# A stick-breaking attention stage: the negated sigmoid written over its scores in PSUM and scanned there

**Trace summary.** The page is one execution under the profiler, slowest core; times in us unless marked ns, Lnnn a source line. Parts: engine busy times, 40 slices in busy tenths (PEclk is TensorE's granted clock), DMA queues, the critical chain, the costliest instruction groups (busy, mean ns, idle before and its releaser), DMA issues.

```text
span 967.0 us, 11701 instructions; the slowest of 8 cores (959.1 to 967.0 us)
## 1 busy us (share of the span) xinstructions
PE 912.4 (94%) x4052; PEld 672.9 (70%) x4052; DVE 659.4 (68%) x533; ACT 485.7 (50%) x502; POOL 140.2 (15%) x83
## 2 busy tenths in 40 slices
PE   4999999999999999999889899999999998699997
PEld 2788888888888888666666666766667655466774
DVE  6644433444434456866699478899998878788996
ACT  3422212222212223555646368778777656477775
POOL 5200000000000016145489010000000016000000
PEclk9999999999999999999899699999999999699999
DMA  8533222232222232723435889999999999299993
GB/s 270 188 99 119 87 87 87 93 114 99 87 90 84 98 121 88 237 99 121 148 107 139 206 232 339 343 343 335 339 340 343 338 339 278 38 320 342 343 334 124
DMA packets 31721, 191.93 MB, mean 198 GB/s; under 512 B 5760, under 2 KB 6080, under 8 KB 10032
## 3 DMA queue, kind: packets, MB, share of 16 engines
q1 hardware_dynamic: 24992, 179.06, 54.8%
q0 software_dynamic: 2624, 9.33, 3.8%
q10 hardware_dynamic: 4048, 2.80, 1.1%
HBM read 189.87 MB, written 1.30 MB: 198 GB/s over the span
## 4 chain that ended last, share of the span: by engine, by line
PE 70%; DVE 11%; DMA 8%; issue 4%; ACT 3%; POOL 2%; ACTq 1%; DVEq 0%; POOLq 0%; SPq 0%
PE ps L530 42%; PE ps L603 23%; DVE w_lo L1312 5%; DMA w_raw<-weights 4%; DMA page<-cache_k,index 3%; ACT w_hi L934 2%; PE ps L614 2%; POOL page L1789 2%; DMA x<-xt 1%; DVE y_raw L1675 1%; DVE sg_p L1441 1%; PE ps L710 1%; PE ps L728 1%; PE ps L805 0%; DVE sg_m L1435 0%
## 5 line engine op out<-in xcount | busy, mean ns | idle before, releaser
L1312 DVE TENSOR_TENSOR w_lo<-w_raw,w_hi 128x2048 fp32r<-128x2048 f32 x107 | 244.2, 2291 | 61.2 <-ACT w_hi L934 60.4
L934 ACT ACTIVATE w_hi<-w_raw 128x2048 fp32r<-128x2048 f32 x107 | 204.0, 1911 | 118.5 <-PE ps L530 81.1
L530 PE MATMUL ps<-h_hi,w_hi 128*128 128x512 f32 x480 | 194.7, 406 | 13.5 <-DVE h_lo L1318 12.7
L530 PE MATMUL ps<-h_hi,w_lo 128*128 128x512 f32 x480 | 191.8, 400 | 0.0
L530 PE MATMUL ps<-h_lo,w_hi 128*128 128x512 f32 x480 | 191.6, 399 | 0.0
L1312 DVE TENSOR_TENSOR w_lo<-w_more,w_hi 128x2048 fp32r<-128x2048 f32 x57 | 129.7, 2288 | 16.2 <-ACT w_hi L934 15.4
L603 PE MATMUL ps<-w_hi,n_hi 128*96 128x512 f32 x312 | 124.6, 399 | 9.5 <-DVE n_lo L1550 5.8
L934 ACT ACTIVATE w_hi<-w_more 128x2048 fp32r<-128x2048 f32 x57 | 108.9, 1915 | 29.3 <-PE ps L603 23.0
L603 PE MATMUL ps<-w_hi,n_lo 128*96 128x512 f32 x312 | 123.1, 395 | 0.0
L603 PE MATMUL ps<-w_lo,n_hi 128*96 128x512 f32 x312 | 122.5, 393 | 0.0
L530 PEld LDWEIGHTS ps<-h_hi,w_hi 128*128 128x128 f32 x480 | 91.5, 191 | 39.1 <-issue 18.5
(11 more groups left out here) (212 smaller groups left out, 1139.5 us busy)
## 6 DMA issues: line engine op xcount, KB each, us to landing
w_raw<-weights SPq DMA_DIRECT2D x109, 1024.0 KB, 12.8
w_more<-weights SPq DMA_DIRECT2D x60, 1024.0 KB, 16.6
x<-xt ACTq DMA_DIRECT2D x4, 512.0 KB, 9.3
w_raw<-weights SPq DMA_DIRECT2D x2, 512.0 KB, 7.1
con<-consts SPq DMA_DIRECT2D x1, 384.0 KB, 10.1
out_y<-x_tok SPq DMA_DIRECT2D x2, 192.0 KB, 2.1
out_k<-k_t ACTq DMA_DIRECT2D x1, 256.0 KB, 3.0
s_conv<-state POOLq DMA_DIRECT2D x1, 240.0 KB, 6.9
```

The source lines that it names most:

```text
L530: ins = pe.matmul(slot(o), wt[:, pair_slot(u), w], mv[:, k, 0:SEQ], start=first and n == 0, stop=last and n == 2)
L934: act.activation(w_hi[:, n % SPLIT, :], raw(u), ACT.Copy).then_inc(split_hi, 1)
L1312: dve.tensor_tensor(w_lo[:, n % SPLIT, :], raw(SPLITS[n]), w_hi[:, n % SPLIT, :].bitcast(F32), ALU.subtract).then_inc(split_lo, 1)
```

**Starting point.**

| | before |
|---|---|
| three timed runs, us | 971.64, 980.17, 986.94 (median 980.17) |
| profiled execution, us | 968.9 |
| its span (slowest core), us | 967.0 |
| spans of the 8 cores, us | 959.1 to 967.0 |
| busy PE, DVE, ACT, POOL, us | 912.4, 659.4, 485.7, 140.2 |

**Task.**

```python
z = jnp.einsum('bqhd,bkhd->bhqk', q, k) * scale + bias[None, :, None, None]
mask = k_pos[None, :] < q_pos[:, None]
log_not = jnp.where(mask, jax.nn.log_sigmoid(-z), 0.0)
after = lax.cumsum(log_not, axis=3, reverse=True) - log_not
a = jnp.where(mask, jnp.exp(jax.nn.log_sigmoid(z) + after), 0.0)
out = jnp.einsum('bhqk,bkhd->bqhd', a, v)          # 16 heads of 64
```

**Modification.** The sigmoid of -z no longer goes to `sg_m` in SBUF; it is written over the scores in their PSUM bank, after the sigmoid of z, with a wait between the two. VectorE scans it there in place, and reads it there for the weights. The scores of a pair wait for the weights of the pair before last (`w_ok`), where they waited for its sigmoids (`sp_ok`). The order in which keys and values are made (`KV`) and the step lists of TensorE, ScalarE and VectorE are new; the list of ScalarE has two more table loads (11 for 9). The values 0 to 2 are made earlier, the last two pairs of scores before half steps 28 and 29, and the step `sample` next to last.

```diff
-KV = (("k", 0), ("k", 1), ("v", 0), ("k", 2), ("k", 3), ("v", 1), ("k", 4), ("k", 5), ("v", 2), ("k", 6), ("k", 7), ("v", 3),
+KV = (("k", 0), ("k", 1), ("v", 0), ("v", 1), ("k", 2), ("k", 3), ("v", 2), ("k", 4), ("k", 5), ("v", 3), ("k", 6), ("k", 7),
       ("v", 4), ("v", 5), ("v", 6), ("v", 7))
 PE_STEPS = (
...
-    ("half", 27), ("sums", 7), ("scores", 6), ("value_t", 5), ("half", 28), ("turned", 10), ("half", 29),
-    ("turned", 11), ("half", 30), ("out", 5), ("half", 31), ("value_t", 6), ("turned", 12), ("scores", 7),
-    ("sample", 0), ("turned", 13), ("value_t", 7), ("turned", 14), ("out", 6), ("turned", 15), ("out", 7),
+    ("half", 27), ("out", 4), ("scores", 6), ("half", 28), ("value_t", 5), ("turned", 11), ("scores", 7), ("half", 29),
+    ("out", 5), ("turned", 12), ("half", 30), ("value_t", 6), ("turned", 13), ("half", 31), ("out", 6), ("turned", 14),
+    ("value_t", 7), ("turned", 15), ("sample", 0), ("out", 7),
 DVE_STEPS = (
...
-    ("spread", 1), ("page", 3), ("sums", 3), ("out", 0), ("keys", 2), ("keys", 3), ("lo", 4), ("evac", ("v", 1)),
-    ("page", 4), ("product", 2), ("page", 5), ("weights", 2), ("product", 3), ("evac", ("k", 4)), ("weights", 3),
-    ("page", 6), ("evac", ("k", 5)), ("product", 4), ("sums", 4), ("page", 7), ("weights", 4), ("page_bias", 0),
+    ("out", 0), ("spread", 1), ("evac", ("k", 3)), ("page", 3), ("sums", 2), ("lo", 5), ("keys", 2), ("evac", ("v", 2)),
+    ("product", 2), ("page", 4), ("sums", 3), ("weights", 2), ("product", 3), ("page", 5), ("evac", ("k", 4)),
+    ("weights", 3), ("product", 4), ("weights", 4), ("page", 6), ("product", 5), ("weights", 5), ("out", 1),
+    ("page", 7), ("keys", 3), ("page_bias", 0), ("evac", ("k", 5)), ("sums", 4), ("lo", 6), ("page_sums", 0),
...
-        v_tok, q_tok, sg_m, sg_p, zs, ls, sps, runs = stage_memory(
+        v_tok, q_tok, _, sg_p, zs, ls, sps, runs = stage_memory(
...
                 if hp > 1:
-                    pe.wait_ge(sp_ok, 2 * hp - 2)
+                    pe.wait_ge(w_ok, 2 * hp - 2)
...
             def sigmoids(h):
                 act.wait_ge(z_mm, h + 1)
-                if h > 1:
-                    act.wait_ge(w_ok, h - 1)
-                act.activation(sg_m[0:QN, h % 2, :], ps[0:QN, score_bank(h), :], ACT.Sigmoid, scale=-1.0,
-                               bias=minus_bias[0:QN, h:h + 1]).then_inc(sm_ok, 1)
                 if h > 2:
                     act.wait_ge(wt_mm, h - 2)
-                act.activation(sg_p[0:QN, h % 3, :], ps[0:QN, score_bank(h), :], ACT.Sigmoid,
-                               bias=vec[0:QN, COL_BIAS + h:COL_BIAS + h + 1]).then_inc(sp_ok, 1)
+                z = ps[0:QN, score_bank(h), :]
+                act.activation(sg_p[0:QN, h % 3, :], z, ACT.Sigmoid, bias=vec[0:QN, COL_BIAS + h:COL_BIAS + h + 1]).then_inc(sp_ok, 1)
+                act.wait_ge(sp_ok, h + 1)
+                act.activation(z, z, ACT.Sigmoid, scale=-1.0, bias=minus_bias[0:QN, h:h + 1]).then_inc(sm_ok, 1)
...
             def later_product(h):
                 dve.wait_ge(sm_ok, h + 1)
-                row = sg_m[0:QN, h % 2, :][:, ::-1]
+                row = ps[0:QN, score_bank(h), :][:, ::-1]
                 dve.tensor_tensor_scan(row, row, zero_row, 1.0, ALU.mult, ALU.max).then_inc(scan_ok, 1)
...
                 p = sg_p[0:QN, h % 3, 0:SEQ - 1]
-                dve.tensor_tensor(p, p, sg_m[0:QN, h % 2, 1:SEQ], ALU.mult).then_inc(w_ok, 1)
+                dve.tensor_tensor(p, p, ps[0:QN, score_bank(h), 1:SEQ], ALU.mult).then_inc(w_ok, 1)
```

More of the change, by code:

```diff
@@ L132 @@
     ("half", 0), ("half", 1), ("half", 2), ("half", 3), ("query_t", 0), ("sums", 0), ("half", 4), ("spread", 0),
[L133 to L139, removed]
-    ("half", 27), ("sums", 7), ("scores", 6), ("value_t", 5), ("half", 28), ("turned", 10), ("half", 29),
-    ("turned", 11), ("half", 30), ("out", 5), ("half", 31), ("value_t", 6), ("turned", 12), ("scores", 7),
-    ("sample", 0), ("turned", 13), ("value_t", 7), ("turned", 14), ("out", 6), ("turned", 15), ("out", 7),
+    ("scores", 0), ("half", 5), ("sums", 1), ("half", 6), ("value_t", 0), ("half", 7), ("half", 8), ("turned", 0),
+    ("value_t", 1), ("half", 9), ("turned", 1), ("half", 10), ("out", 0), ("half", 11), ("sums", 2), ("scores", 1),
+    ("half", 12), ("half", 13), ("scores", 2), ("value_t", 2), ("sums", 3), ("half", 14), ("half", 15), ("turned", 2),
+    ("half", 16), ("turned", 3), ("half", 17), ("sums", 4), ("out", 1), ("turned", 4), ("turned", 5), ("out", 2),
+    ("scores", 3), ("half", 18), ("half", 19), ("later", 0), ("scores", 4), ("value_t", 3), ("sums", 5), ("half", 20),
+    ("turned", 6), ("half", 21), ("half", 22), ("turned", 7), ("half", 23), ("out", 3), ("scores", 5), ("sums", 6),
+    ("turned", 8), ("half", 24), ("turned", 9), ("half", 25), ("sums", 7), ("half", 26), ("value_t", 4), ("turned", 10),
+    ("half", 27), ("out", 4), ("scores", 6), ("half", 28), ("value_t", 5), ("turned", 11), ("scores", 7), ("half", 29),
+    ("out", 5), ("turned", 12), ("half", 30), ("value_t", 6), ("turned", 13), ("half", 31), ("out", 6), ("turned", 14),
+    ("value_t", 7), ("turned", 15), ("sample", 0), ("out", 7),
 )
@@ L145 @@
     ("hi", 2), ("query_factor", 0), ("square", 0), ("hi", 3), ("query_t", 0), ("key_factor", 0), ("square", 1),
[L146 to L154, removed]
@@ L155 @@
-    ("keys_stored", 0), ("turned", 10), ("sigmoids", 13), ("turned", 11), ("out", 5), ("hi", 10), ("value_t", 6),
-    ("turned", 12), ("sigmoids", 14), ("sigmoids", 15), ("sampled", 0), ("turned", 13), ("value_t", 7), ("out", 6),
-    ("turned", 14), ("turned", 15), ("out", 7),
+    ("table", 1), ("sigmoids", 0), ("sigmoids", 1), ("table", 0), ("key_factor", 1), ("value_t", 0), ("hi", 4),
+    ("turned", 0), ("value_t", 1), ("turned", 1), ("square", 2), ("out", 0), ("hi", 5), ("square", 3),
+    ("key_factor", 2), ("table", 1), ("sigmoids", 2), ("sigmoids", 3), ("value_t", 2), ("sigmoids", 4), ("table", 0),
@@ new lines @@
+    ("key_factor", 3), ("hi", 6), ("turned", 2), ("square", 4), ("table", 1), ("sigmoids", 5), ("turned", 3),
+    ("out", 1), ("turned", 4), ("turned", 5), ("table", 0), ("softplus", 0), ("out", 2), ("key_factor", 4),
+    ("square", 5), ("table", 1), ("sigmoids", 6), ("hi", 7), ("value_t", 3), ("sigmoids", 7), ("table", 0),
+    ("weights", 0), ("turned", 6), ("key_factor", 5), ("square", 6), ("table", 1), ("sigmoids", 8), ("turned", 7),
+    ("sigmoids", 9), ("hi", 8), ("out", 3), ("sigmoids", 10), ("turned", 8), ("sigmoids", 11), ("square", 7),
@@ L158 @@
+    ("turned", 9), ("table", 0), ("key_factor", 6), ("key_factor", 7), ("value_t", 4), ("hi", 9), ("out", 4),
+    ("turned", 10), ("table", 1), ("sigmoids", 12), ("keys_stored", 0), ("value_t", 5), ("turned", 11),
+    ("sigmoids", 13), ("sigmoids", 14), ("out", 5), ("turned", 12), ("sigmoids", 15), ("value_t", 6), ("turned", 13),
+    ("hi", 10), ("out", 6), ("turned", 14), ("value_t", 7), ("turned", 15), ("sampled", 0), ("out", 7),
 )
@@ L160 @@
     ("lo", 2), ("evac", ("k", 0)), ("normed", 0), ("evac", ("k", 1)), ("sums", 0), ("lo", 3), ("keys", 0),
-    ("spread", 0), ("evac", ("v", 0)), ("page", 0), ("sums", 1), ("product", 0), ("page", 1), ("weights", 0),
-    ("product", 1), ("evac", ("k", 2)), ("keys", 1), ("weights", 1), ("page", 2), ("evac", ("k", 3)), ("sums", 2),
-    ("spread", 1), ("page", 3), ("sums", 3), ("out", 0), ("keys", 2), ("keys", 3), ("lo", 4), ("evac", ("v", 1)),
-    ("page", 4), ("product", 2), ("page", 5), ("weights", 2), ("product", 3), ("evac", ("k", 4)), ("weights", 3),
@@ L165 @@
-    ("page", 6), ("evac", ("k", 5)), ("product", 4), ("sums", 4), ("page", 7), ("weights", 4), ("page_bias", 0),
[L166 to L173, removed]
+    ("spread", 0), ("evac", ("v", 0)), ("product", 0), ("sums", 1), ("page", 0), ("page", 1), ("weights", 0),
@@ new lines @@
+    ("evac", ("v", 1)), ("product", 1), ("keys", 1), ("weights", 1), ("lo", 4), ("evac", ("k", 2)), ("page", 2),
+    ("out", 0), ("spread", 1), ("evac", ("k", 3)), ("page", 3), ("sums", 2), ("lo", 5), ("keys", 2), ("evac", ("v", 2)),
+    ("product", 2), ("page", 4), ("sums", 3), ("weights", 2), ("product", 3), ("page", 5), ("evac", ("k", 4)),
+    ("weights", 3), ("product", 4), ("weights", 4), ("page", 6), ("product", 5), ("weights", 5), ("out", 1),
+    ("page", 7), ("keys", 3), ("page_bias", 0), ("evac", ("k", 5)), ("sums", 4), ("lo", 6), ("page_sums", 0),
@@ new lines @@
+    ("out", 2), ("keys", 4), ("evac", ("v", 3)), ("page_weights", 0), ("product", 6), ("weights", 6), ("sums", 5),
+    ("lo", 7), ("product", 7), ("evac", ("k", 6)), ("weights", 7), ("keys", 5), ("product", 8), ("evac", ("k", 7)),
+    ("weights", 8), ("product", 9), ("sums", 6), ("out", 3), ("weights", 9), ("product", 10), ("lo", 8),
+    ("evac", ("v", 4)), ("sums", 7), ("weights", 10), ("product", 11), ("weights", 11), ("keys", 6), ("evac", ("v", 5)),
+    ("keys", 7), ("out", 4), ("lo", 9), ("product", 12), ("weights", 12), ("evac", ("v", 6)), ("product", 13),
```

(2 more changed lines are left out.)

**Outcome.** Run time went up by 0.93%.

The changed kernel is slower by 0.9%: 1.0093 times the kernel before, 95% interval 1.0062 to 1.0124. Six runs of it took 979.7 to 983.9 us, median 981.8. The six of the kernel before beside them took 969.5 to 1062.2, median 982.6; the ratio leaves out the executions of either kernel in which the cores of a die ran at a lower clock, which is why it differs from the ratio of the medians.

What follows compares the result with a forecast made beforehand. TensorE was taken to set the attention stage's pace, largely waiting for VectorE's weights; 5 us of idle time and 4 of clock, 9 us passed on whole, led from 972 to 980 us to 968 us, range 956 to 981.

Steps and rivals of the forecast that it cites:

- What bounds the stage: Attention stage: TensorE sets the pace, busy 140.6 of 152 us; 11.4 us idle and 10.6 us lost clock can be won.
- VectorE's part: Attention stage after about 475 us: VectorE busy nearly throughout; TensorE's idle time, lower clock and stage end come to some 14 us.
- the chain through the gathered pages: Attention stage before about 475 us: the chain of waits runs through gathered pages, which the change doesn't shorten.
- VectorE's delay in SBUF: Attention stage: 16 scans and 16 weight products delayed 17.9 us beside GpSimd; nearly all expected to go with PSUM.
- 9 us of it back as 5 of idle time and 4 of clock: TensorE after about 475 us: 9 us of some 14 regained, 5 of idle time and 4 of clock.
- The shorter tail behind the last half step: End of the attention stage: a shorter tail after the last half step, included in the 9 us gain, no separate size.
- the stage's end is passed on whole: After the attention stage: the 9 us gain passes on whole, the next stage running at a DMA share of 0.97.
- The other way that was named, to about 990 us: Attention stage: PSUM scans twice as long, 19 us more, held banks delay scores, VectorE sets pace; slower by over 2%: 0.06.
- Its start, 972 to 980 us: Whole kernel before the change: time of the lower two runs, from which the forecast of 968 us was made.

**Why the prediction was wrong.**

**The cause of the loss.** The kernel is 0.9% slower because the new lists bring the last gather (an indirect load) of a value page, cached values of the sample rows, behind a store of 8 KB. The store writes the sample keys in 1,024 pieces of 8 bytes; while it is under way, and for some microseconds more, hardly anything else moves: 0.56 MB in 12 us. The gather took 22 us, and TensorE waited 11.1 us for its page at a step that stands ahead of the last head pair's output. Its granted clock, which is low at the end of the stage in the kernel before too, stood at 0.50 of full speed, that is 1.2 GHz, from about 1 us into this pause to the stage's end, so that the 32 small matmuls behind the wait took 6.95 us, where they had taken 3.70 to 5.23 over the cores. With this one store left out the changed kernel took 965.2 us beside 966.8 of the kernel before, one execution of each; with both stores of the keys left out 0.9967 of it (0.9939 to 0.9995). The 1 MB weight loads that start at 539 us make it worse: with these held back and the stores in place the wait was still 7.7 to 8.7 us, but the six cores whose clock stayed at 0.98 took 966.5 to 970.7 us, about halfway between the kernel before beside it (960.0 to 964.9) and the changed one (969.5 to 980.7). Without the small store the same loads cost nothing that shows.

**What bounds the stage: right, and read too narrowly.** TensorE does set the pace, but its list is in order, so any transfer that a step in it waits for is on the path. The prediction counted VectorE's part, took the chain through the gathered pages as one that the change doesn't shorten, and put nothing down for its getting longer. It slipped early: a key gather issued at 436 us took 10.4 us to land, where some 4 were usual. The first value gather was then issued at 477 to 481 us over the cores, at 469 to 474 before, and the last at 521 to 527, at 515 to 517 before.

**VectorE's delay in SBUF: right.** The prediction put 17.9 us down to GpSimd beside it (its own terms, 19.4 and 11.0 us of 48.5, leave 18.1) and expected nearly all of it to go. It measured 18.2 us: scans from 26.2 to 19.5 us, weight products from 22.3 to 10.8. This agrees with the Trainium skill, "SBUF — State Buffer", section "Who interferes with whom", by which a VectorE instruction with two inputs in SBUF contends with a GpSimd instruction that reads SBUF, and one with at most one such input, outside the two-port modes, does not. The GpSimd operation beside the scan of 3.41 us was an addition of pages (494.58 to 497.25 us), and not a product.

**The step that failed: 9 us of it back as 5 of idle time and 4 of clock.** VectorE's time did not become TensorE's. With the scan in PSUM alone, under the old lists, the kernel took 1.0016 of the time before (0.9963 to 1.0069): the wait of 7.2 us for the weights turned into one of 7.6 us at the scores, whose bank is held until the weights are made. With the new lists and without the 8 KB store some 3 us of idle time came back: from 475 us to its last output TensorE was idle for 2.6 to 4.9 us over the cores, where it had been 5.2 to 7.0. Of the clock nothing did: from 542 to 554 us it was 0.50 there on the slowest core, as it was from 541 to 555 us in the kernel before. And the changed kernel lost more than that to the wait of 11.1 us, for which the prediction has no term. Its half steps (the 32 groups of matmuls that make keys and values) ended when they had ended before, at 533 to 540 us against 536 to 538: some steps of the tail now lie ahead of the last of them, and there is a new wait of 3.1 to 4.4 us for the second sample query to be spread. How much each of the two took was not tried.

**"The shorter tail behind the last half step": wrong in sign.** The steps moved ahead did shorten the tail's own work: with the small store left out, the last half step to the last output step took 10 to 12 us, where it had been 13 to 16. But the tail's one step that depends on a transfer, moved next to last, came to end it, and in the changed kernel it took 18 to 25 us. That the stage's end is passed on whole held, with the other sign and more: over the cores of the profiled executions (medians) the stage ended 10 us later and the span is 12 us longer. The rest lies behind the stage, and was gone with the weight loads held back.

**The other way that was named, to about 990 us, did not happen as named.** The scan in PSUM was not twice as long: 1.220 us, against 1.21 for an undisturbed one in SBUF. The banks held until the weights are made did hold back the scores, by the 7.6 us above, and cost nothing that can be measured. The new lists alone, with the scan in SBUF, took 979.8 and 982.0 us beside 967.8 of the kernel before, which shows that the lists depend on the short scans, and that the two halves of the change cannot be priced one by one and added.

**The size.** 968 us with a range of 956 to 981 was forecast, 981.8 measured, just above it. That the change stayed within 2%, to which 0.79 was given, came true by luck: through a loss that the prediction did not have, and not through its gain. Its start, 972 to 980 us, was high as well: in the later runs the kernel before took 967.8 us, the median of 25.

**What to carry to other kernels.**

When engines work off fixed lists, price a new order by what each transfer meets, not by busy times alone: note at what time every small store is issued, and keep scattered stores of a few bytes a piece away from any load that a later step waits for, or well behind it. Time freed on an engine is worth only what the next wait leaves of it: look for the wait that will replace the one taken away, above all where a buffer is now held longer. And put a step that depends on a long chain of transfers where its wait holds up the least.

**What the runs showed of the hardware.**

An 8 KB store to HBM, written in 1,024 pieces of 8 bytes just behind one of 256 KB, held up transfers on the three queues in use for over 10 us: with it 0.56 MB moved in 12 us, without it 2.05 MB in 11 us. Much of the hold-up came after its own packets: from 533 to 536 us its queue moved nothing more, and 20 packets of weights, 0.16 MB, took the engines' whole time. The kernel before has the same store, and a load of 1 MB beside it took 14.1 us there, where 5 to 7 were usual; nothing waited for it. The Trainium skill, "DMA: Bandwidth & Descriptors", section "Queues, rings and completion order", says that each DMA engine goes round its queues packet by packet. The gather's queue moved no packet from 527 to 539 us, so this gave it no share here, unless its packets were not in the queue yet, which the trace does not show. The Trainium skill, "DMA: Bandwidth & Descriptors", section "Specifications", puts the least transfer for full rate at 512 bytes, with a read-modify-write below it; no run here shows the latter. The store of the prompt keys, in 1,024 pieces of 256 bytes, did not hold the gather up: with it alone the gather landed after 8.2 to 10.3 us, and with neither after 7.8 to 11.0.
